# A joined chunk step in the S5 scan, a reordered opening, and later mixing

## What was changed

The parts, with the diff cut to its core:

- Opening: modulation blocks 4 to 11 of layer 0 leave the S stage and are taken one after each V, U and GA half, the last two behind GB's first half. S starts with its first half of weights; loads of x and of weights wait for each other in a fixed order; pieces of the tables are taken in another order, and one table array moves.
- Scan: both products of a chunk step become one operation of 1024 elements over a coefficient array `adv` (re, re, im, -im), and the two closing adds become one with the halves swapped. The first pass steps seven of the eight blocks, and the state at the end of the sequence is formed after the second pass. The advance counts change, and the masking of the mixing matrices follows the samples' states.
- U takes its units block by block for the last two column tiles and mixes three units behind; its scan advances are four in five units.
- The S5 kernel of block k + 1 is formed after the first output group of block k; the down order of tiles begins with 3.
- ScalarE's scaled mixing matrices wait for the reciprocal, not for `WI`; its copies of states are spaced differently; the samples' advance on GpSimd waits for the first Q.

```diff
-DOWN = [4, 3, 2, 1, 0]
+DOWN = [3, 4, 2, 1, 0]
...
-        ada = [] if l == 0 else [10, 11]
+        ada = list(range(4, 12)) if l == 0 else [10, 11]
         seq += [("S", l, 0), ("S", l, 1)]
-        if l == 0:
-            seq += [("ada", 0, b) for b in range(4, 12)]
...
+    late_a = [bA[:].bitcast(F32).rearrange("p (k n) -> p k n", k=8)[:, :, c:c + 64] for c in (832, 896, 960, 624, 688)]
+    late_a.append(wsm[:].rearrange("p h t -> p (h t)").rearrange("p (k n) -> p k n", k=8))
...
+    def u_units(half):
+
+        blocks = range(4 * half, 4 * half + 4)
+        return [(m, ti) for ti in (0, 1, 2) for m in blocks] + [(m, ti) for m in blocks for ti in (3, 4)]
...
-            slots = [weights(("S", 0, 0)), weights(("S", 0, 1))]
+            slots = [weights(("S", 0, 0))]
             for ti in UP:
-                s_tile(0, slots, ti, 0, 4)
+
+                m0 = 4 if ti < 2 else 2
+                s_tile(0, slots, ti, 0, m0)
                 if ti + 1 < 5:
                     stat(N, ti + 1)
-                if ti:
-                    ada(0, 3 + 2 * ti)
-                s_tile(0, slots, ti, 4, 8)
-                if ti < 4:
-                    ada(0, 4 + 2 * ti)
+                if ti == 0:
+                    slots.append(weights(("S", 0, 1)))
+                s_tile(0, slots, ti, m0, 8)
...
-                slots = [weights(("S", l + 1, 0)), weights(("S", l + 1, 1))]
-                s_tile(l + 1, slots, 0)
+                slots = [weights(("S", l + 1, 0))]
+                s_tile(l + 1, slots, 0, 0, 4)
                 stat(N, 4)
+                slots.append(weights(("S", l + 1, 1)))
+                s_tile(l + 1, slots, 0, 4, 8)
...
-            units = [(m, ti) for ti in UP for m in range(4 * half, 4 * half + 4)]
-            for n in range(len(units) + 2):
+            units = u_units(half)
+            for n in range(len(units) + 3):
                 if n < len(units):
                     m, ti = units[n]
                     t0, tn = TU[ti]
                     bank = banks.take(e, act_done, ("U", l, m, ti))
                     project(bank, s, m % 4, hb, t0, tn, ("U", l, m, ti))
-                if n >= 2:
-                    mix(l, *units[n - 2])
+                if n >= 3:
+                    mix(l, *units[n - 3])
...
-                s_next = None
-                if k < 7:
-                    s_next = kernel_of(l, k + 1)
-                    ys = kt_bank[l, k + 1]
-                else:
-                    ys = banks.take(e, act_done, ("zs", l, 7))
+                s_next = kernel_of(l, k + 1) if k == 0 else None
...
+                    if b == 3 and 0 < k < 7:
+                        s_next = kernel_of(l, k + 1)
+                ys = kt_bank[l, k + 1] if k < 7 else banks.take(e, act_done, ("zs", l, 7))
...
-                if n >= 9 and n % 4 == 1:
-                    state_copy(l, (n - 9) // 4)
+                if n >= 9 and n % 3 == 0:
+                    state_copy(l, n // 3 - 3)
...
+            swap = lambda t: t[:, :, ::-1, :]
+
+
+            adv = s5c[:, 2:6, :].rearrange("p a g -> p (a g)").rearrange("p (c g r) -> p c g r", c=2, r=2)
+            imag = arena[:, 512:544]
+            step_re = adv[:, 0, :, 0]
+
+            def products(now, n):
+
+                last()
+                tt(arena[:, 512:1536].rearrange("p (c g b) -> p c g b", c=2, b=8)[:, :, :, 0:n],
+                   now.rearrange("p g r b -> p (g r) b")[:, :, 0:n].unsqueeze(1).to_broadcast([128, 2, 64, n]),
+                   adv[:].rearrange("p c g r -> p c (g r)").unsqueeze(3).to_broadcast([128, 2, 64, n]), ALU.mult)
...
-                tt(T13, Hs, bc(A8R, 8), ALU.mult)
-                yield
-                tt(T24, Hs, bc(A8I, 8), ALU.mult)
+                products(Hs, 8 if i == 1 else 7)
                 yield
                 last()
                 tt(pair(T13), Qb[i], pair(T13), ALU.add)
                 yield
                 last()
-                tt(Hs[:, :, 0, :], T13[:, :, 0, :], T24[:, :, 1, :], ALU.subtract)
-                tt(Hs[:, :, 1, :], T13[:, :, 1, :], T24[:, :, 0, :], ALU.add)
+                tt(Hs[:, :, :, 0:7], T13[:, :, :, 0:7], swap(T24)[:, :, :, 0:7], ALU.add)
...
-            for b in range(1, 8):
+            for b in range(1, 7):
...
+            at_end = H2[1][:, :, :, 7:8]
+            last()
+            tt(Ta, at_end, bc(step_re, 1), ALU.mult)
+            tt(Tb, at_end, bc(adv[:, 1, :, 0], 1), ALU.mult)
+            last()
+            tt(end, end, Ta, ALU.add)
+            last()
+            tt(end[:, :, 0, :], end[:, :, 0, :], Tb[:, :, 1, :], ALU.subtract)
+            tt(end[:, :, 1, :], end[:, :, 1, :], Tb[:, :, 0, :], ALU.add, ("chn", l))
...
+                if n % 5:
+                    advance(chain, 1)
...
-            mask_matrices(l)
             states(l)
             sample_states(l)
+            mask_matrices(l)
             chain = scan(l)
-            advance(chain, 50)
+            advance(chain, 33)
...
+            advance(chain, 30)
...
+            if key == ("S", 0, 1):
+                e.wait_ge(x_ld[1], x_ld[1].at("first"))
+            if key == ("V", 0, 0):
+                e.wait_ge(x_ld[3], x_ld[3].at("first"))
...
-        e.wait_ge(w_ld[2], w_ld[2].at(("ada", 0, 2)))
+        e.wait_ge(w_ld[1], w_ld[1].at(("S", 0, 0)))
         h.dma_start(out=xt(1), in_=cols(xT3, 1)).then_inc(x_ld[1].sem, x_ld[1].dma("first"))
-        e.wait_ge(w_ld[0], w_ld[0].at(("ada", 0, 3)))
+        e.wait_ge(w_ld[2], w_ld[2].at(("S", 0, 1)))
         h.dma_start(out=xt(2), in_=cols(xT3, 2)).then_inc(x_ld[2].sem, x_ld[2].dma("first"))
-        e.wait_ge(w_ld[1], w_ld[1].at(("S", 0, 0)))
+        e.wait_ge(x_ld[2], x_ld[2].at("first"))
```

More of the change, by code:

```diff
@@ L242, in build_once @@
     late_h = [hb[:].bitcast(F32).rearrange("p (k n) -> p k n", k=8)[:, :, 624 + 64 * i:688 + 64 * i] for i in range(2)]
-    late_a = [bA[:].bitcast(F32).rearrange("p (k n) -> p k n", k=8)[:, :, 624 + 64 * i:688 + 64 * i] for i in range(6)]
+    late_a = [bA[:].bitcast(F32).rearrange("p (k n) -> p k n", k=8)[:, :, c:c + 64] for c in (832, 896, 960, 624, 688)]
+    late_a.append(wsm[:].rearrange("p h t -> p (h t)").rearrange("p (k n) -> p k n", k=8))
     in_tb = [tb[:, 2 * i:2 * i + 2, :].rearrange("p a n -> p (a n)").bitcast(F32).rearrange("p (k n) -> p k n", k=8) for i in range(2)]
@@ L348, in weights @@
             used[0] += 1
-            e.wait_ge(w_ld[SLOT[n]], w_ld[SLOT[n]].at(key))
-            return SLOT[n]
+            e.wait_ge(w_ld[n % NWS], w_ld[n % NWS].at(key))
+            return n % NWS
         def project(bank, s, mm, src, t0, tn, key):
@@ L451, in out_norm_and_fu0 @@
             N = ("n2", l)
[L452 to L455, removed]
+            out_tile(l, slots, DOWN[0])
+            for j in range(1, 5):
+                out_tile(l, slots, DOWN[j])
+                stat(N, DOWN[j - 1])
             slots = [weights(("fu0", l, 0))]
-            fu0_tile(l, slots, 4, 0, 4)
+            fu0_tile(l, slots, DOWN[0], 0, 4)
             slots.append(weights(("fu0", l, 1)))
-            fu0_tile(l, slots, 4, 4, 8)
-            stat(N, 0)
-            for ti in (3, 2, 1, 0):
+            fu0_tile(l, slots, DOWN[0], 4, 8)
+            stat(N, DOWN[4])
+            for ti in DOWN[1:]:
                 fu0_tile(l, slots, ti)
@@ L737, in stage_slot @@
             return i, aux_b[:, 1024 * i:1024 * i + 1024]
-        e.wait_ge(dve_done, dve_done.at(("state", l - 1, 31)))
+        e.wait_ge(dve_done, dve_done.at(("chn", l - 1)))
         e.wait_ge(act_done, act_done.at(("state", l - 1, 31)))
@@ L1087, in scaled_matrices @@
         def scaled_matrices(l, half, ti):
-            e.wait_ge(dve_done, dve_done.at(("WI", l)))
+            e.wait_ge(dve_done, dve_done.at(("vrec", l)))
+            e.wait_ge(dve_done, dve_done.at(("wsm", l)))
             e.wait_ge(dve_done, dve_done.at(("nd", ("n1", l), 4)))
@@ L1098, in u_stage @@
                 scaled_matrices(l, half, 0)
-                for ti in UP:
-                    if ti < 3:
+                for m, ti in u_units(half):
+                    if ti < 3 and m == 4 * half:
                         scaled_matrices(l, half, ti + 1)
                     t0, tn = TU[ti]
[L1103 to L1106, removed]
+                    e.wait_ge(mm_done, mm_done.at(("U", l, m, ti)))
+                    slot = tb_slot(("U", l, m, ti))
+                    done(h.activation(out=slot[:, 0:tn], in_=pst_of["U", l, m, ti][:, 0:tn], func=AF.Gelu_apprx_tanh), ("U", l, m, ti))
         def state_copy(l, i):
@@ L1125, in gb_half @@
             for n, (m, ti) in enumerate(half_units("GB")[20 * half:20 * half + 20]):
-                if n % 2 == 0:
-                    state_copy(l, 8 + 10 * half + n // 2)
+                if n % 2:
+                    state_copy(l, 11 + 10 * half + n // 2)
                 t0, tn = TT[ti]
@@ L1147, in s5_out @@
                                       func=AF.Gelu_apprx_tanh), ("z", l, k, b))
```

(100 more changed lines are left out.)

7 lines of the change are left out of this document (1 added, 6 removed).

## What the kernel has to compute

```python
def trunk(x, c, h0, p):
    for l in range(2):
        mod = silu(c) @ w_ada[l] + b_ada[l]            # six vectors of 1024
        h = rmsnorm(x, g1) * (1 + sc1) + sh1
        pu, pv, ps, pga, pgb = split(h @ w_in[l])      # U, V, S, GA, GB: 1024 columns each
        v = rmsnorm(gelu(pv), g_v)
        y_a = gelu(pu) * causal_chunk_mix(v, w_spatial, b_spatial)   # chunks of 128 rows
        # S5: h_t = a * h_(t-1) + B s_t, complex, 64 groups x 64 states
        y = (h_states @ C).real + d_skip * ps
        z = gelu(y); y_b = z * sigmoid(z @ w_glu + b_glu)
        x = x + gt1 * ((sigmoid(pga) * y_a + sigmoid(pgb) * y_b) @ w_out)
        h = rmsnorm(x, g2) * (1 + sc2) + sh2
        x = x + gt2 * (relu(h @ w_ff1) ** 2 @ w_ff2)
    return rmsnorm(x, g_final), last S5 states, v of the samples
```

## The kernel as it stood

| | |
|---|---|
| time, median of 3 runs (range) | 2180.89 us (2180.17 to 2181.43) |
| the profiled execution: its time, its span | 2172.47 us, 2170.9 us |
| PE busy / DVE busy / ACT busy | 1944.1 (90%) / 1268.2 (58%) / 922.2 us (42%) |
| PE busy, 0 to 80 us | 7.4 of 80 us |
| PE busy, 80 to 200 us (the S stage of layer 0) | 76.1 of 120 us |
| PE busy, 300 to 325 us (end of V, start of U, layer 0) | 11.6 of 25 us, granted clock 0.73 |
| PE busy, 500 to 550 us (S5 output, layer 0) | 36.5 of 50 us, granted clock 0.83 |
| PE busy, 1300 to 1350 and 1500 to 1550 us (the same, layer 1) | 36.5 and 34.1 of 50 us, granted clock 0.86 and 0.83 |
| PE idle at 298.8 us until the first mixing matmul | 14.12 us |
| PE idle until the first state matmul of the S5 output (508.7 us) | 11.30 us |
| PE idle until the third S5 kernel (517.4 us), for its table's load | 4.79 us |
| 512 KB weight load, issue to landing | 8.0 to 8.4 us |

### One profiled run, no edit

How to read it: one execution, slowest core, us unless ns; L and a number is a source line. 1 busy time by engine, 2 the same in 40 slices (tenths; PEclk the granted TensorE clock), 3 DMA queues, 4 the chain that set the end, 5 groups by cost and what they waited for, 6 DMA issues and landing times.

```text
span 2170.9 us, 38301 instructions; the slowest of 8 cores (2161.8 to 2170.9 us)
## 1 busy us (share of the span) xinstructions
PE 1944.1 (90%) x13512; PEld 1068.9 (49%) x13512; DVE 1268.2 (58%) x2914; ACT 922.2 (42%) x1847; POOL 156.1 (7%) x203
## 2 busy tenths in 40 slices
PE   1257979997999999999998997997999999999997
PEld 0134435553555555555554643554455555555553
DVE  5674788883356357575554388888155524333347
ACT  3761554444437442525146474444444731211113
POOL 1012000100000011011001000000100000000000
PEclk9988989998999999999999998999999999999998
DMA  9876311111652237676437223110354232222214
GB/s 189 194 136 106 60 26 21 33 33 55 145 131 45 40 62 133 111 130 126 74 115 195 52 40 57 25 32 18 97 117 114 40 54 34 33 38 40 40 20 157
DMA packets 156460, 171.87 MB, mean 79 GB/s; under 512 B 7728, under 2 KB 151216, under 8 KB 156144
## 3 DMA queue, kind: packets, MB, share of 16 engines
q0 software_dynamic: 91728, 99.40, 28.9%
q1 hardware_dynamic: 31104, 50.71, 7.4%
q10 hardware_dynamic: 33440, 19.31, 3.4%
HBM read 225.32 MB, written 32.96 MB: 119 GB/s over the span
## 4 chain that ended last, share of the span: by engine, by line
PE 70%; DVE 16%; DMA 6%; issue 4%; ACT 2%; ACTq 0%; DVEq 0%; POOL 0%; POOLq 0%
PE ps L354 53%; DVE sb_arena L1250 12%; PE ps L355 8%; DMA sb_wts<-w_ada 3%; PE ps L580 3%; DMA sb_wts<-w_in 2%; PE ps L587 2%; PE ps L479 2%; PE ps L376 1%; DVE sb_aux L1250 1%; DVE sb_arena L816 1%; PE ps L512 1%; ACT sb_aux L664 1%; PE ps L365 1%; DVE sb_bA L816 0%
## 5 line engine op out<-in xcount | busy, mean ns | idle before, releaser
L354 PE MATMUL ps<-sb_hb,sb_wts 128*128 128x416 bf16 (+2 forms) x4480 | 908.2, 343 | 62.2 <-DMA sb_wts<-w_in 34.3
L354 PEld LDWEIGHTS ps<-sb_hb,sb_wts 128*128 128x128 bf16 x4480 | 432.7, 99 | 415.2 <-issue 87.0
L1312 DVE SCALAR_TENSOR_TENSOR sb_x<-ps,sb_mod,sb_x 128x416 f32<-128x416 f32 (+1 forms) x400 | 248.2, 641 | 169.8 <-PE ps L355 168.9
L354 PE MATMUL ps<-sb_bB,sb_wts 128*128 128x416 bf16 (+1 forms) x1680 | 334.8, 339 | 6.1 <-DVE sb_bB L1250 5.7
L354 PE MATMUL ps<-sb_bA,sb_wts 128*128 128x416 bf16 (+1 forms) x1680 | 332.3, 338 | 1.3 <-ACT sb_bA L1149 1.3
L1035 ACT ACTIVATE sb_tb<-ps 128x416 bf16<-128x416 f32 (+1 forms) x320 | 157.2, 514 | 340.4 <-PE ps L355 320.9
L354 PEld LDWEIGHTS ps<-sb_bB,sb_wts 128*128 128x128 bf16 x1680 | 164.8, 98 | 136.9 <-issue 9.8
L354 PEld LDWEIGHTS ps<-sb_bA,sb_wts 128*128 128x128 bf16 x1680 | 164.0, 98 | 129.6 <-issue 1.5
L355 PE MATMUL ps<-sb_hb,sb_wts 128*128 128x416 bf16 (+3 forms) x640 | 218.5, 341 | 0.0
L1250 DVE TENSOR_TENSOR sb_arena<-sb_arena,sb_s5c 128x512 f32<-128x512 f32 (+1 forms) x276 | 169.3, 645 | 14.7 <-DVE sb_bB L1250 0.5
L1000 ACT ACTIVATE sb_hb<-sb_x 128x416 bf16<-128x416 f32 (+1 forms) x200 | 94.5, 535 | 183.7 <-DVE sb_x L1312 137.8
(11 more groups left out here) (146 smaller groups left out, 1738.9 us busy)
## 6 DMA issues: line engine op xcount, KB each, us to landing
sb_wts<-w_ff POOLq DMA_DIRECT2D x64, 512.0 KB, 8.0
sb_wts<-w_ada POOLq DMA_DIRECT2D x48, 512.0 KB, 8.4
sb_wts<-w_in POOLq DMA_DIRECT2D x40, 512.0 KB, 8.2
sb_x<-xT SPq DMA_DIRECT2D x8, 1664.0 KB, 21.0
sb_wts<-tctab POOLq DMA_DIRECT2D x16, 640.0 KB, 4.3
xs<-sb_x SPq DMA_DIRECT2D x4, 1664.0 KB, 6.1
sb_x<-xs SPq DMA_DIRECT2D x4, 1664.0 KB, 19.4
yT<-sb_x SPq DMA_DIRECT2D x4, 1664.0 KB, 6.2
```

The source lines that it names most:

```text
L354: h.matmul(bank[:, 0:tn], lhsT=wts[:, s, k, 128 * mm:128 * mm + 128], rhs=bufk(src, k, t0, tn), start=(k == 0), stop=False)
L1312: done(h.scalar_tensor_tensor(out=x[:, m, 0:hc], in0=p[:, 0:hc], scalar=mod[:, gate + m, 0:1], in1=x[:, m, 0:hc], op0=ALU.mult, op1=ALU.ad ...
```

## On the chip

Change in run time: -4.8%.

| | before | after |
|---|---|---|
| time, median | 2180.99 us | 2078.0 us |
| ratio, 95% interval | | 0.9522 [0.9503, 0.9541] |
| profiled execution: its time, its span | 2172.47, 2170.9 us | 2077.93, 2076.4 us |
| PE / DVE / ACT busy | 1944.1 / 1268.2 / 922.2 us | 1932.5 / 1234.2 / 921.8 us |

The change saves 4.8%. An execution of 2228.68 us in the slower state is left out of the ratio. The profiled execution of before was 8.5 us quicker than its timed median, so the two traces differ by less (94.5 us in span) than the two medians (103.0).

The account below looks back on a forecast made before the run. The prediction took TensorE to bound most of the span, idle behind VectorE's scan and behind loads and evacuations in the opening. Its sum was 2180.9 - 60 - 20 - 4 = 2097 us, range 2076 to 2122.

Parts of the forecast that it names:

- the two stages named: TensorE idle behind VectorE's state scan in each layer, 60 us to save together, and in the opening, net 20 us.
- the layers' scan stages: Waits ahead of mixing and after GA shrink with a shorter scan: about 16 and 14 us a layer, together 60 us.
- the rest: The second layer's S weights and the changed order in OUT give 4 us more.
- The step on the opening: Splitting S halves and spacing sample loads starts S some 20 us earlier; with modulation blocks moved, opening 38 us shorter, net 20.
- The price of moving the modulation blocks: In layer 0 they return as about 10 us of matmuls and 8 us from GB's second half reloading late.
- The 14.1 us wait ahead of mixing: TensorE's wait before mixing should vanish: V's matmuls end last; about 16 us a layer with half-clock matmuls.
- the 11.3 us wait ahead of the state matmuls: After GA, 58 scan pieces remain instead of 89, so most of this wait goes; about 14 us a layer in all.
- The step on the third unit of lag: Ahead of mixing, the third unit covers the scaled matrices, as part of TensorE's 14.1 us wait vanishing.
- The strongest way to be slower: Scan's joined product at half the assumed rate: step 4.0 us, 58 us more a layer, about 2270 us; slower overall 0.03.

## Review

### Why the prediction was right, and where it was not

The forecast was 2097 us; the kernel took 2078.0, inside the range of 2076 to 2122, near its lower end. The direction and the two stages named were right; the terms were not sized alike, and the number owes something to luck.

- **Main cause.** TensorE stood idle behind VectorE's queue, in the scan and in the opening, and the change takes work out of that queue or puts it behind what TensorE waits for. The largest single part is the scan with its place in the order: put back alone, the kernel took 2110.36 us, 32 more, the last matmul came 34 us later on the cores that kept their clock (in this trace and the next some cores ran a stretch at a granted clock of 0.81, of which the last section tells), and waits of 8.9 us ahead of mixing and 11.3 us ahead of the state matmuls were back in layer 1. The opening is the other part. Layer 0's first Q matmul comes at 158.0 us instead of 209.1, 51.1 us earlier. Two things carry this, each shown by taking it back alone. With the table pieces again ahead of the first norm, the first Q came 24.7 us later and the last matmul 17.6 us later on the cores that kept their clock (2116.24 us in all); with modulation blocks 4 to 11 back in the S stage the first Q came 28.7 us later and the last matmul 8.4 us later (2085.85 and 2088.12 us). VectorE is busy 18.9 and 18.8 of 20 us from 60 to 100 us, as these lines of the changed kernel's windows show (third busy time), so what stands ahead of a norm or an evacuation is paid by TensorE.

```profile
60.00:80.00 20.00, 11.50 (x40) 4.62 (x40) 18.88 (x33) 15.54 (x29) 1.48 (x2) 0.67 0.59 140
80.00:100.00 20.00, 16.28 (x81) 8.55 (x82) 18.84 (x32) 18.22 (x32) 1.28 (x2) 0.80 0.69 199
```

- **What was not taken apart.** The last matmul came 98 us earlier. These three parts give some 60 of it by the last matmul (34, 17.6 and 8.4). Another 16.5 lie in the stretches behind the S5 output, and some 20 are left for U's unit order, the place of the S5 kernels, the split S halves and what the parts do together.
- **The sum came near because its errors offset each other in part.** The prediction gave the layers' scan stages 60 us, the opening 20 net and the rest 4. By the stage times it was 50 us from the first Q to the end of the S5 output of both layers (23.8 in layer 0, measured with the modulation blocks left in the S stage, and 26.3 in layer 1), 32 net in the opening (51.1 less the 19.4 that moving the blocks costs layer 0), and 16.5 in the rest. One term was 10 us too large, two were 12 too small.
- **The step on the opening failed in its reason.** It said that splitting the S halves and spacing the sample loads starts S some 20 us earlier, and that the opening gets 38 us shorter. S did start 21.7 us earlier, but with the loads' order alone taken back it started only 6.5 us later, and with the order of the table pieces alone taken back 15.5 us later. The prediction read the wait that the trace put down to the first S weights (28.7 us) as the only limit. In the kernel before the normalised tile was ready at 80.4 us and the first S matmul started at 87.4, so the weights could cost 7 us and no more:

```profile
75.28 5.09 ACT L1022 ACTIVATE sb_hb<-sb_aux,sb_mod 128x416 bf16<-128x416 f32 x8
87.43 2.58 PE L354 MATMUL ps<-sb_hb,sb_wts 128*128 128x416 bf16 x7 [28.68 <-DMA sb_wts<-w_in]
```

  Nine table pieces stood ahead of that tile on VectorE, and six do now. The prediction did not price the reordering of the table pieces at all, and so the opening came out 13 us too small.
- **The price of moving the modulation blocks was about right.** It was 10 us of matmuls and 8 of waiting. Measured: 19.4 us given back between the first Q and the end of layer 0's S5 output. Two new waits, 4.5 us for a table and 8.2 for GB's second half, are 12.7 us. Net of the 19.4, moving the blocks is worth about 9 us.
- **The scan was the right cause, sized somewhat too high.** The step was put at 2.6 and 2.8 us and took 2.72 and 2.92; the joined product was estimated at 1.15 us and took 1.23. The rows of before gave more than 1.15: 256 elements more cost a pair of operations 0.53 us (1.29 less 0.76), and a single add of 512 took 0.69, so one of 1024 comes to an estimated 1.22. The 14.1 us wait ahead of mixing went entirely, as forecast, and of the 11.3 us wait ahead of the state matmuls 3.8 to 3.9 us stayed in layer 1. In that layer the stage from V to the last mixing got 14.2 us shorter where 16 were forecast, and from the first S5 kernel to the end of the S5 output 11.0 where 14 were. Splitting the joined operations alone cost 0.5%, 7 to 11 us: the change's most visible part is the smaller part of its scan gain. The rest lies in the seven-block pass (0.20 us in each of some 30 steps, 6 us a layer) and in V's normalisation standing behind some 22 scan steps instead of 24; these two were not separated.
- **The step on the third unit of lag failed.** It said that mixing three units behind U, not two, covers the time in which ScalarE scales the mixing matrices. With mixing two units behind, the wait for them was 0.4 us and the stage from V to the last mixing was 4.1 and 2.5 us shorter, since 16-column mixings no longer waited for the gelu of U units. In the one execution of that kernel the third unit costs; it does not help.
- **The rest was sized too low.** The second layer's S weights and the down order were given 4 us; the stretch from the S5 output to the second layer's Q got 12.1 us shorter. Counted unit by unit, about 5.6 us of it arises up to the end of OUT and its norm, and the remainder at the second layer's S, where a wait for weights was (5.6 us on core 0). What each edit does there is argued from the traces, not tested. The last stretch of the kernel, not touched but for the down order, is 4.4 us shorter.
- **The strongest way to be slower did not occur.** A joined product at half the assumed rate would have taken 2.3 us; it took 1.23.

### What to carry to other kernels

When the trace names a load as what ended a wait, look at what else would have ended it a few microseconds later: here an engine's queue was done only 7 us ahead of the weights, and its order was worth more than the loads'. Joining two independent operations on VectorE saved 0.06 us where their fixed parts already overlapped; leaving out an eighth of the elements saved more, 0.20 us a step. Work moved from a waiting stage to a full one should be priced together with the weight slots that it holds there. A longer lag between producer and consumer is not free: here the third unit came with 4.4 us of waits in layer 0 that are nearly gone with two. And before a time is put down to an edit, compare the granted clock of each core in the same stage.

### What the runs showed of the hardware

The granted clock can lie at 0.81, neither full nor half speed, on some cores and not on others, while TensorE is busy. With the table pieces back in their old order, cores 0 and 2 waited alike in the opening (26.8 and 26.6 us against 24.8 and 24.9 us for the same two causes), both with short pauses in Q. From 260 to 280 us the granted clock was 1.00 on core 0 and 0.81 on core 2, with TensorE busy 20.0 and 19.8 of 20 us. From about 240 us on, core 0 took 10.52 us for 48 matmuls of 512 columns and core 2 10.77 us for 39. Core 3 had 0.81 as well, the six others did not. The same level came in two more traces: on cores 0 and 1 with the old scan put back (320 to 420 us), and on cores 0, 1, 4 and 5 with the loads' order put back (200 to 240 us). The traces of the kernel before, of the changed one, of the split operations, of two units of lag and of the modulation blocks put back have no such stretch. In each case both cores of a pair had it (0 and 1, 2 and 3, 4 and 5). Why it came to these is open.

It costs time that is not the edit's. Core 2 was 20.3 us behind core 0 at its first mixing, of which 1.9 us were there at the first Q. Since the slowest core is the time, the taken-back order of the table pieces looks twice as dear (about 40 us by the ratios) as on the cores without such a stretch (17.6 us).
